# Levels on four array tiles and a recurrence on two column halves, in a hybrid attention and RWKV-7 block

**Trace summary.** One profiled execution on the slowest core, in us unless ns is written; L12 is line 12 of the kernel. 1 busy time (PEld: TensorE's weight loads), 2 busy tenths in 40 slices (PEclk: granted clock), 3 DMA queues, 4 the chain that ended last, 5 costly groups with the idle time before them and its releaser, 6 DMA issues.

```text
span 493.4 us, 9952 instructions; the slowest of 8 cores (481.5 to 493.4 us)
## 1 busy us (share of the span) xinstructions
PE 441.2 (89%) x4374; PEld 297.1 (60%) x4374; DVE 225.4 (46%) x361; ACT 152.3 (31%) x260; POOL 50.5 (10%) x94
## 2 busy tenths in 40 slices
PE   0498999989999989799999999999987959999994
PEld 0175777667685743488777767999964433444332
DVE  3768677557865899925423212244423150010003
ACT  4626444634541220500430112366520120120001
POOL 8211211001110011500000000011200000000000
PEclk9999999979999989969999968799985988988886
DMA  8836474231107077813562332930049999999960
GB/s 215 173 67 148 120 227 122 67 86 53 32 1 217 3 218 219 272 70 88 143 195 74 122 88 88 313 137 2 3 122 312 310 298 310 331 324 340 312 256 22
DMA packets 61242, 80.19 MB, mean 163 GB/s; under 512 B 7632, under 2 KB 29552, under 8 KB 61200
## 3 DMA queue, kind: packets, MB, share of 16 engines
q1 hardware_dynamic: 58272, 77.31, 51.9%
q10 hardware_dynamic: 2928, 2.26, 2.5%
HBM read 78.22 MB, written 1.05 MB: 161 GB/s over the span
## 4 chain that ended last, share of the span: by engine, by line
PE 74%; DVE 16%; ACT 4%; issue 3%; POOL 2%; DVEq 0%; ACTq 0%; POOLq 0%
PE PS L510 23%; PE PS L473 16%; PE PS L672 8%; PE PS L525 5%; DVE Tt L1291 3%; PE PS L813 3%; PE PS L824 3%; PE PS L760 2%; DVE PS L1319 2%; DVE stmp L1316 2%; PE PS L796 1%; PE PS L800 1%; PE PS L632 1%; PE PS L840 1%; PE PS L841 1%
## 5 line engine op out<-in xcount | busy, mean ns | idle before, releaser
L473 PE MATMUL PS<-r1h,whi 128*128 128x512 f32 x136 | 57.0, 419 | 9.5 <-DVE r1l L1188 5.0
L473 PE MATMUL PS<-r1l,whi 128*128 128x512 f32 x136 | 55.4, 407 | 0.0
L473 PE MATMUL PS<-r1h,wlo 128*128 128x512 f32 x136 | 55.3, 407 | 0.0
L510 PE MATMUL PS<-ring,hown 128*64 128x128 f32 (+3 forms) x252 | 48.2, 419 | 2.4 <-DMA ring<-w_in 2.3
L884 ACT ACTIVATE ytmp<-PS 128x512 f32<-128x512 f32 (+2 forms) x25 | 14.6, 584 | 109.6 <-PE PS L510 109.1
L473 PEld LDWEIGHTS PS<-r1h,whi 128*128 128x128 f32 x136 | 27.1, 199 | 24.2 <-issue 17.8
L510 PE MATMUL PS<-panel,hf 128*64 128x512 f32 x128 | 33.7, 677 | 1.7 <-issue 1.7
L510 PE MATMUL PS<-panel,f 128*64 128x512 f32 x128 | 34.3, 701 | 0.0
L525 PEld LDWEIGHTS PS<-fold,ytmp 128*128 128x128 f32 x176 | 24.7, 219 | 13.1 <-issue 10.8
L473 PEld LDWEIGHTS PS<-r1h,wlo 128*128 128x128 f32 x136 | 27.0, 198 | 6.1
L473 PEld LDWEIGHTS PS<-r1l,whi 128*128 128x128 f32 x136 | 27.1, 199 | 5.3
(11 more groups left out here) (235 smaller groups left out, 738.0 us busy)
## 6 DMA issues: line engine op xcount, KB each, us to landing
ring<-w_in SPq DMA_DIRECT2D x32, 512.0 KB, 5.5
panel<-w_up SPq DMA_DIRECT2D x16, 1024.0 KB, 19.0
panel<-w_down SPq DMA_DIRECT2D x16, 1024.0 KB, 16.7
raw<-w_in SPq DMA_DIRECT2D x17, 512.0 KB, 4.2
ring<-w_br SPq DMA_DIRECT2D x8, 512.0 KB, 4.1
panel<-w_br SPq DMA_DIRECT2D x4, 1024.0 KB, 8.6
panel<-w_out SPq DMA_DIRECT2D x4, 1024.0 KB, 13.3
xs<-xT SPq DMA_DIRECT2D x4, 512.0 KB, 7.4
```

Source lines behind the costliest of these rows:

```text
L473: r = mm(bank(bank_), w[:, n % 2, kc, :], x[:, kc, :], start=(kc == 0 and k == 0), stop=(kc == KC - 1 and k == 2))
L510: r = mm(acc[rows, cs], lhs(kc), buf[:, i, cs], start=(kc < step), stop=(kc >= kcs - step and q1 == 4))
```

**Old kernel.**

| | us |
|---|---|
| Median of three runs | 494.75 |
| Lowest and highest | 493.67, 495.3 |
| Profiled execution | 495.08 |
| Its span on core 1, the slowest | 493.4 |
| Spans of the other cores | 481.5 to 490.2 |
| Busy on core 1: TensorE | 441.2 |
| Busy: VectorE, ScalarE, GpSimd | 225.4, 152.3, 50.5 |

**Computes.**

```python
def step(S, inp):                                   # RWKV-7, for each of 16 heads, S is 64 x 64
    r_t, w_t, k_t, v_t, kk_t, a_t = inp
    s_kk = jnp.einsum('bhij,bhj->bhi', S, -kk_t)
    S = (S * w_t[:, :, None, :]
         + s_kk[..., :, None] * (kk_t * a_t)[:, :, None, :]
         + v_t[..., :, None] * k_t[:, :, None, :])
    return S, jnp.einsum('bhij,bhj->bhi', S, r_t)
...
y_attn = sink_window_attention(q, k, v, attn_sinks, rel_bias)
y_rwkv = rwkv7_time_mix(...)
merged = (gates[:, :, 0] * (y_attn @ w_branch[0]) + gates[:, :, 1] * (y_rwkv @ w_branch[1]))
x = x + rms_norm(merged @ w_out, post_mix_g)
ff = jnp.square(jax.nn.relu(rms_norm(x, pre_ffn_g) @ w_ff_up)) @ w_ff_down
return x + rms_norm(ff, post_ffn_g)
```

**Modification.**

*Levels.* The order within a level becomes head, half, chunk. Chunk o still reads rows 64o of the array, but the output of half hh goes to the columns 64 * (o ^ hh), so that four 64x64 tiles of the array are used in turn, each chunk with a bank of its own (2s + o). The result of a half then lies in other partitions for each chunk; `results` finds it, and evictions are per half and chunk: 64 partitions x 256 elements instead of 128 x 256 for levels 0 to 2, and 32 x 256 twice instead of 32 x 512 for levels 3 and 4. Counts in the waits are doubled.

*Recurrence.* The 16 heads form two groups g (four heads of each half). A group's products go to one bank, half hh to partitions 64hh, that is to a column half of the array, and alternate between the halves. Evictions of UV and additions to the state are per group and half, 64 x 256. The keys of chunks 0 to 6 are multiplied by the chunk's decay beforehand, on ScalarE (`to_chunk_end`, 56 instructions of 128x128 spread over the level units); the old state is multiplied by the decay (`S2`) before the products are there, and only an addition stands behind them. Half of the transposes for chunk c + 2 moves ahead of the products with BK.

```diff
--- before.py
+++ after.py
@@ -225,6 +225,19 @@
             return ap.rearrange("p (n two r) -> p n two r", two=2, r=BLK)[:, :, i, :]
         return ap.rearrange("p h (n two r) -> p h n two r", two=2, r=BLK)[:, :, :, i, :]
 
+    def group(g, hh):
+
+        return bank(3 + g)[64 * hh:64 * hh + 64, 0:4 * HD].rearrange("p (h i) -> p h i", h=4)
+
+    def of_group(ap, g):
+
+        return ap.rearrange("p (hh g h) i -> p g hh h i", hh=2, g=2)[:, g]
+
+    def results(s, o, hh, n):
+
+        c0 = 64 * (o ^ hh)
+        return bank(2 * s + o)[c0:c0 + n, 0:8 * n].rearrange("p (h t) -> p h t", t=n)
+
     def hcol(hh, e, mm):
         return 8 * hh + 4 * e + mm
 
@@ -656,20 +669,21 @@
         def level(u):
 
             pair, k, s = units[u]
-            C, n = 2 * pair + s, CH if k < 3 else CH // 2
+            C = 2 * pair + s
             part = 32 // n_parts[u]
             for x in range(32):
-                oo, i, hh = x // 16, x // 2 % 8, x % 2
-                o, h = (hh + oo) % 2, 8 * hh + i
+                i, hh, o = x // 4, x // 2 % 2, x % 2
+                h, c0 = 8 * hh + i, 64 * (o ^ hh)
                 rows = slice(64 * o, 64 * o + 64)
                 upper = slice(64 * o, 64 * o + 32)
-                out_, lhsT, rhs = (
-                    (rows, Asc[rows, C, h, :], XT[rows, C, h, :]),
-                    (rows, X[rows, C, h, :], Q16[s][rows, h, :]),
-                    (rows, Q16[s][rows, h, :], X[rows, C, h, :]),
-                    (upper, Asc[rows, C, h, 0:32], XT[rows, C, h, 32:]),
-                    (upper, X[upper, C, h, 0:32], Q32[s][upper, h, :]))[k]
-                r = mm(bank(2 * s + hh)[out_, n * i:n * i + n], lhsT, rhs, start=True, stop=True)
+                lhsT, rhs = (
+                    (Asc[rows, C, h, :], XT[rows, C, h, :]),
+                    (X[rows, C, h, :], Q16[s][rows, h, :]),
+                    (Q16[s][rows, h, :], X[rows, C, h, :]),
+                    (Asc[rows, C, h, 0:32], XT[rows, C, h, 32:]),
+                    (X[upper, C, h, 0:32], Q32[s][upper, h, :]))[k]
+                n = 64 if k < 3 else 32
+                r = mm(bank(2 * s + o)[c0:c0 + n, n * i:n * i + n], lhsT, rhs, start=True, stop=True)
                 if x == 31:
                     r.then_inc(S("lv_mm"), 1)
 
@@ -781,16 +795,17 @@
-        def to_tokens(c):
+        def to_tokens(c, halves=(0, 1)):
...
-            for hh in range(2):
+            for hh in halves:
...
                 if c < NCH - 1:
+                    pe.wait_ge(S("bk_sc"), KC * (c + 1))
@@ -804,31 +819,35 @@
         to_tokens(1)
         pe.wait_ge(S("s_zero"), 1)
         for c in range(NCH):
-            for hh in range(2):
-
-                after(pe, "st", 2 * (c - 1) + hh + 1)
-                pe.wait_ge(S("v_ev"), 2 * c + hh + 1)
-                for i in range(8):
-                    h = 8 * hh + i
-                    r = mm(bank(3 + hh)[0:64, CH * i:CH * i + CH], UL[c // 2][c % 2][:, h, :], SV[c % 2][:, h, :],
-                           start=True, stop=True)
+            for g in range(2):
+
+                after(pe, "st", 4 * (c - 1) + 2 * g + 2)
+                pe.wait_ge(S("v_ev"), 2 * c + 2)
+                for x in range(8):
+                    i, hh = x // 2, x % 2
+                    h = 8 * hh + 4 * g + i
+                    r = mm(bank(3 + g)[64 * hh:64 * hh + 64, CH * i:CH * i + CH], UL[c // 2][c % 2][:, h, :],
+                           SV[c % 2][:, h, :], start=True, stop=True)
                 r.then_inc(S("u_mm"), 1)
             if c == NCH - 1:
                 break
-            for hh in range(2):
-                pe.wait_ge(S("u_ev"), 2 * c + hh + 1)
+            if c + 2 < NCH:
+                to_tokens(c + 2, (0,))
+            for g in range(2):
+                pe.wait_ge(S("u_ev"), 4 * c + 2 * g + 2)
                 pe.wait_ge(S("uvv"), c + 1)
-                pe.wait_ge(S("bk_ev"), 2 * c + hh + 1)
-                for i in range(8):
-                    h = 8 * hh + i
-                    r = mm(bank(3 + hh)[0:64, CH * i:CH * i + CH], BK[c % 2][:, h, :], UV[c % 2][:, h, :], start=True,
-                           stop=True)
+                pe.wait_ge(S("bk_ev"), 2 * c + 2)
+                for x in range(8):
+                    i, hh = x // 2, x % 2
+                    h = 8 * hh + 4 * g + i
+                    r = mm(bank(3 + g)[64 * hh:64 * hh + 64, CH * i:CH * i + CH], BK[c % 2][:, h, :], UV[c % 2][:, h, :],
+                           start=True, stop=True)
                 r.then_inc(S("ds_mm"), 1)
             if c + 2 < NCH:
-                to_tokens(c + 2)
-
-
-        pe.wait_ge(S("u_ev"), 2 * NCH)
+                to_tokens(c + 2, (1,))
+
+
+        pe.wait_ge(S("u_ev"), 4 * NCH)
         pe.wait_ge(S("uvv"), NCH)
         pe.wait_ge(S("rT_in"), 64)
         pe.wait_ge(S("bk_ev"), 2 * (NCH - 1))
@@ -1062,8 +1081,16 @@
                 if i0 < start + job_slots <= i1:
                     evict(j)
 
+        def to_chunk_end(u):
+
+            for i in range(7 * KC * u // (len(units) - 2), 7 * KC * (u + 1) // (len(units) - 2)):
+                if i < 7 * KC:
+                    c, m = i // KC, i % KC
+                    A(bk[:, m, c, :], bk[:, m, c, :], ACT.Copy, scale=wc[:, m, c:c + 1]).then_inc(S("bk_sc"), 1)
+
         jobs_done(0, unit_slot[0])
         for u, (pair, k, s) in enumerate(units):
+            to_chunk_end(u)
             if k == 5:
 
                 for hh in range(2):
@@ -1077,10 +1104,9 @@
             if k >= 3:
 
                 act.wait_ge(S("lv_mm"), 10 * pair + 2 * k + s + 1)
-                src = bank(2 * s, 2).rearrange("p (hh x) -> p hh x", hh=2)[64:96, :, 0:8 * 32]
                 dst = Q32[s][64:96] if k == 3 else XT[64:96, 2 * pair + s, :, 32:]
-                A(dst.rearrange("p (hh h) t -> p hh h t", hh=2), src.rearrange("p hh (h t) -> p hh h t", t=32), ACT.Copy) \
-                    .then_inc(S("lv_ev_2"), 1)
+                for hh in range(2):
+                    A(dst[:, 8 * hh:8 * hh + 8, :], results(s, 1, hh, 32), ACT.Copy).then_inc(S("lv_ev_2"), 1)
             jobs_done(unit_slot[u + 1] - 1, unit_slot[u + 1])
             attention(u)
         act.wait_ge(S("g_mm"), 1)
@@ -1114,10 +1140,11 @@
         tokens_out(0)
         tokens_out(1)
         for c in range(NCH):
-            for hh in range(2):
-                act.wait_ge(S("u_mm"), 2 * c + hh + 1)
-                A(UV[c % 2][0:64, 8 * hh:8 * hh + 8, :], bank(3 + hh)[0:64].rearrange("p (h i) -> p h i", h=8), ACT.Copy) \
-                    .then_inc(S("u_ev"), 1)
+            for g in range(2):
+                act.wait_ge(S("u_mm"), 2 * c + g + 1)
+                for hh in range(2):
+                    h = 8 * hh + 4 * g
+                    A(UV[c % 2][0:64, h:h + 4, :], group(g, hh), ACT.Copy).then_inc(S("u_ev"), 1)
             if c + 2 < NCH:
                 tokens_out(c + 2)
 
@@ -1393,22 +1420,20 @@
                 continue
 
             dve.wait_ge(S("lv_mm"), 10 * pair + 2 * k + s + 1)
-            ps = bank(2 * s, 2).rearrange("p (hh h t) -> p hh h t", hh=2, t=CH) if k < 3 else \
-                bank(2 * s, 2).rearrange("p (hh x) -> p hh x", hh=2)[:, :, 0:8 * 32].rearrange("p hh (h t) -> p hh h t", t=32)
-            for i in range(2):
-                if k < 3:
-                    hs = slice(8 * i, 8 * i + 8)
-
-                    now = halves16(ps[:, i], 0 if k == 2 else 1)
+            for hh in range(2):
+                hs = slice(8 * hh, 8 * hh + 8)
+                if k >= 3:
+                    dst = Q32[s][0:32] if k == 3 else XT[0:32, C, :, 32:]
+                    nc.vector.tensor_copy(dst[:, hs, :], results(s, 0, hh, 32)).then_inc(S("lv_ev"), 1)
+                    continue
+                for o in range(2):
+                    rows = slice(64 * o, 64 * o + 64)
+                    now = halves16(results(s, o, hh, 64), 0 if k == 2 else 1)
                     if k == 0:
-                        TT(halves16(Q16[s][:, hs, :], 1), now, mask, M_).then_inc(S("lv_ev"), 1)
+                        TT(halves16(Q16[s][rows, hs, :], 1), now, mask[rows], M_).then_inc(S("lv_ev"), 1)
                     else:
-                        dst = halves16(XT[:, C, hs, :], 1) if k == 1 else halves16(X[:, C, hs, :], 0)
+                        dst = halves16(XT[rows, C, hs, :], 1) if k == 1 else halves16(X[rows, C, hs, :], 0)
                         TT(dst, now, dst, A_).then_inc(S("lv_ev"), 1)
-                elif i == 0:
-
-                    dst = Q32[s][0:32] if k == 3 else XT[0:32, C, :, 32:]
-                    nc.vector.tensor_copy(dst.rearrange("p (hh h) t -> p hh h t", hh=2), ps[0:32]).then_inc(S("lv_ev"), 1)
             attention(u)
 
         dve.wait_ge(S("bvb"), 1)
@@ -1427,17 +1452,19 @@
         dve.wait_ge(S("v_ev"), 2)
         nc.vector.tensor_copy(UV[0][64:128], SV[0][64:128]).then_inc(S("uvv"), 1)
         dve.wait_ge(S("wcT_in"), 64)
+        dve.wait_ge(S("s_zero"), 1)
         for c in range(NCH - 1):
```

(21 more changed lines are left out.)

8 lines of the change are left out of this document (4 added, 4 removed).

**Forecast.** Levels bound by TensorE, the recurrence by TensorE and ScalarE loops of nearly one length. Gains of 9.6 us (levels) and 9.5 us (recurrence), 19.1 us off 494.75, gave 475.7 us; own range 472 to 479.5, 8-in-10 range 470.5 to 483.0.

**Effect.** Change in run time: -2.6%.

The changed kernel takes **481.04 us** (median of 4 runs, 478.88 to 484.43) against 494.38 us for the kernel before on the same chip (4 runs, 493.67 to 495.3): ratio 0.974, 95% interval 0.9684 to 0.9795. The time lies in the range on record and 5.3 us above the forecast, outside its own narrower range.

The account below looks back on a forecast made before the run.

Parts of the forecast that it names:

- Levels k < 3, 11.8 us: Levels 0 to 2: four-tile halves take 0.62 instead of 1.08 us on TensorE, saving 11.8 us with the first level.
- VectorE, -2.2 us: Levels: TensorE waits for VectorE's four evictions, losing 1.9 us in the first pair and 0.3 us in the second.
- the rival with 0.14: VectorE becomes the bound of the levels, whose gain is then 6 to 7 us: 488 us, halfway 483; chance 0.14.
- k = 3 and 4, 0 with a bound of 3: Levels 3 and 4: records can hardly come closer, so no gain; bounds 0 and, at half their time, 3 us.
- the slower rival: TensorE's gaps in the recurrence lower its granted clock, costing more than the gain: 497 us or more; chance 0.04.
- Keys' scaling, 0: 56 instructions on ScalarE during the level units, 0.3 us each, cost nothing; bound 0 to 7 us.
- Recurrence, 9.5 us: Recurrence: period 4.63 instead of 5.82 us, five times, plus 1.6 us in chunk 5 and 1.9 in the last two.
- 0.71 us a pair: Recurrence: ScalarE's four UV evictions of 0.38 us overlap, taking 0.71 us a pair and 1.42 us a chunk.
- The rival with 0.08: Column halves don't overlap in the recurrence, products stay at 2.0 us, only the levels gain: 485 us; chance 0.08.
- Last stage: The last stage, fed by DMA weights, moves with the recurrence's end, as long as before; the gain passes whole.

Follow-up runs that it names:

- the run with softmax moved: Changed kernel with the first pair's softmax passes on VectorE moved from units 2, 3, 5 and 6 to 6, 7, 9 and 10: 481.3 us, ratio 0.973.
- the run with the old form: Changed kernel with levels k = 3 and 4 in the old matmul order and at the old PSUM places: 482.7 us, ratio 0.979.
- the stretched halves: Changed kernel with 12 of the 16 matmuls of each half of levels k = 0, 1, 2 issued twice: 494.3 us, ratio 0.999.

**Why the prediction was right in sign and 6 us too high in gain.**

**Levels k < 3, 11.8 us.** Held: 0.63 us a half. **VectorE, -2.2 us.** About right, partly by luck: four evictions take 1.78 us and not 1.52, and yet the two waits are 1.8 us. That the time lies in VectorE was the rival with 0.14; the run with softmax moved excludes it. The Trainium skill's warning ("TensorEngine Tiling (Array Packing)", PSUM Bottleneck) is seen in these waits and is no more than they are.

**k = 3 and 4, 0 with a bound of 3.** Wrong. I took 32 records in 0.69 us as a floor for any form; they take 0.38 us and 16 records 0.26. The rows give 8 x (0.62 - 0.38) + 16 x (0.37 - 0.26) = 3.7 us, over my bound; the run with the old form gives 2.2 to 3.3.

**What was missing: instruction supply, and behind it the clock.** Without the clock, and so without the 0.8 us that the forecast had for a first level at the lower clock, the levels should have gained 24 x (1.08 - 0.63) - 1.8 + 3.7 = 12.7 us. Less clock they gained 85.5 - 74.8 = 10.7; of the other 2.0, 1.8 us is the growth of the instruction stream's gaps, 1.7 to 3.5 us. Then 11.6 us more at the lower clock (6.6 to 18.2) take 0.45 x 11.6 = 5.2 us: 5.5 remain. With the 0.37 of the 40 cores for the levels after, the clock's part is 0.37 x 18.2 - 0.45 x 6.6 = 3.8 us, and 1.6 us stay unexplained. The step of the prediction that failed is the slower rival's: it looked for TensorE's gaps and for the lower clock in the recurrence, where TensorE did wait but no core was at the lower clock, and let the levels keep the clock of before. The earlier trace rows had the warning: a level at the lower clock behind a wait of 3.87 us. Its price of 0.45 us for a us fits the levels before; after, it is 0.3 to 0.45. That the gaps are the instruction stream's is shown by the stretched halves; that idle time can bring this loss is shown by the wait of 3.5 us imposed in the kernel before. That the four-tile form is not needed is shown by the old levels, where the clock fell behind gaps of 1 to 1.5 us. Not settled is what tells a gap with a fall behind it from one without: 2.3 us in the old form was followed by nothing. Nor is it tested why a block's end costs 2 us on one core and nothing on the next.

The Trainium skill ("Runtime: NRT & Kernel Launch", Instruction fetch mechanics) has the refill in blocks of 16 KB, which agrees with the grid here, and calls the cost of crossing a boundary mostly hidden; here it was up to 2.1 us in the changed kernel, and 3.5 us a core in the levels against 1.7 before.

**Keys' scaling, 0.** Held, although an instruction costs 0.39 us: levels less clock 85.8 against 85.5 us.

**Recurrence, 9.5 us.** The mechanism held (ScalarE's loop is the bound, TensorE waits, S x wc is off the path), 7.1 us came. The mis-sized term is UV: "0.71 us a pair" by overlap as between two 64x512; four take 1.59, 0.40 each. With the idle time ahead of the keys, 0.84 instead of 0.72, the period is 4.91 and not 4.63, 1.4 us over five; chunk 5 took 3.58 instead of 3.2, the last two 5.25 instead of 4.5. That is 2.5 us, the whole of what is missing (9.5 - 7.1 = 2.4). What I did not see is that the loop's idle time could be filled by another order of ScalarE's work.

**Column halves.** The rival with 0.08 fell: 1.15 us instead of 2.08 for the products, though each weight load uses the same rows of the array as the matmul ahead of it. The Trainium skill ("TensorE: Matmul & The Clock Gate", Part 3, The mechanism) has weight loads overlap running matmuls only where the row group differs, by which the 2.08 us would have stayed; the trace has 1.15.

**Last stage.** Held: 130.7 us before and after.

The whole: 5.5 + 0.8 + 7.1 = 13.4 us by the stages, against the 13.3 us measured. The stages are means over the cores of one execution each and the time is that of the slowest core, so that so close a sum is partly luck; the 0.8 us ahead of the recurrence was not forecast, and its cause was not looked for.

**What to carry to other kernels.**

When a stage of many small matmuls gets faster, ask next how fast its instructions arrive, and look at "issue" waits at equal distances in the instruction stream; a wait removed ahead of such a point may only move the stop. Price the granted clock for the stage that changes, not only for the stage that gets gaps: here a third to a half of the levels' gain went into it. In a loop bound by an engine of ordered evictions, try the order of the evictions before giving a part of them to another engine.

**What was not expected of the hardware.**

- TensorE stops on some cores, for 0.6 to 2.1 us in the changed kernel and 3.6 us on one core with the levels alone, at places some 127 matmul records apart, as far as a 16 KB block of its instructions reaches: 1.7 us a core in the levels before, 3.5 after.
- Four-tile matmuls with 32 columns: 16 matmuls of 64 rows in 0.38 us, 8 of 32 rows in 0.26 us.
- Behind an imposed idle time of 3.5 us the granted clock was at its lower level, 1.2 GHz, for 13.7 us on eight of eight cores; behind one of 2.3 us elsewhere in the levels on none; but behind gaps of 1 to 1.5 us at record 2750 it fell in the old levels too, on six of seven cores.
- Evictions of 64x256 that alternate between halves of the partitions: 0.45 us apart on VectorE, 0.40 on ScalarE.
